# The 16 step-size columns of a hybrid layer's input projection: tokens become the stationary operand instead of the weights

## What was changed

The dt tile is computed the other way round: for each block of 128 tokens the tokens' hi or lo part is the stationary operand (128 x 128) and the weights' 16 columns move, so that the result has 128 tokens on partitions and 4 x 16 values along the free axis. The first two token blocks stand where the first half of the tile stood, the last two where the second half stood. VectorE scales the result by per-token columns into the buffer "dt", the four transposes and their semaphore go away, the bias is added in place, and the pieces of the softplus chain and of the cumulative sums get earlier places in the order.

```diff
@@ -1517,8 +1517,18 @@
             if j and self.t0 + j > 1:
                 pe.wait_ge(Z.evacuated, self.t0 + j - 1)
             pe.wait_ge(R.split, n + 1)
-            width = 16 if name == "dt" else P
-            for k in range(KT):
+            if name == "dt":
+                for t in range(LT):
+                    tok, o = slice(t * P, (t + 1) * P), out[:, 16 * t:16 * t + 16]
+                    if t == 2:
+                        yield at + 1
+                    for k in range(KT):
+                        hi, lo = self.H.pair[0][:, k, tok], self.H.pair[1][:, k, tok]
+                        w = slice(k * P, k * P + 16)
+                        pe.matmul(o, hi, R.hi[:, s, w], start=k == 0, stop=False)
+                        pe.matmul(o, hi, R.lo[:, s, w], start=False, stop=False)
+                        mm = pe.matmul(o, lo, R.hi[:, s, w], start=False, stop=k == KT - 1)
+            for k in range(KT if name != "dt" else 0):
                 if k == 4:
                     yield at + (0.5 if j < 6 else 1)
                 if j == 0:
@@ -1527,11 +1537,11 @@
                     self.norm.sums(pe)
                 if j == 1 and k == 5:
                     self.norm.bring_back(pe)
-                m = slice(k * P, k * P + width)
+                m = slice(k * P, (k + 1) * P)
                 hi, lo = self.H.pair[0][:, k], self.H.pair[1][:, k]
-                pe.matmul(out[0:width], R.hi[:, s, m], hi, start=k == 0, stop=False)
-                pe.matmul(out[0:width], R.hi[:, s, m], lo, start=False, stop=False)
-                mm = pe.matmul(out[0:width], R.lo[:, s, m], hi, start=False, stop=k == KT - 1)
+                pe.matmul(out, R.hi[:, s, m], hi, start=k == 0, stop=False)
+                pe.matmul(out, R.hi[:, s, m], lo, start=False, stop=False)
+                mm = pe.matmul(out, R.lo[:, s, m], hi, start=False, stop=k == KT - 1)
             mm.then_inc(R.product, 1)
 
     def tiles_scalar(self, act):
@@ -1582,8 +1592,9 @@
                 self.norm.ready(dve)
             ps = self.bank(1 - j % 2)
             if name == "dt":
-                self.wait(dve, "head_sums", 5)
-                dve.tensor_tensor(self.sq[0:16], ps[0:16], rstd[0:16], ALU.mult).then_inc(Z.evacuated, 1)
+                cols = K["rstd_cols"][:, 0:LT].unsqueeze(2).broadcast_to([P, LT, 16])
+                dve.tensor_tensor(self.dt[:], ps[:, 0:LT * 16].rearrange("p (t h) -> p t h", t=LT), cols,
+                                  ALU.mult).then_inc(Z.evacuated, 1)
             else:
                 if 0 <= m < 8:
                     if m >= 2:
@@ -1872,15 +1883,10 @@
 
     def ssd_tensor(self, pe):
         Z, on, K = self.Z, self.on, self.Z.K
-        yield 2.4
-        pe.wait_ge(Z.evacuated, self.t0 + 7)
+        yield 3.2
+        self.wait(pe, "dt_ready", 1)
         self.wait(pe, "q_root", 1)
         o = self.bank(BANK_AUX)
-        for t in range(LT):
-            mm = pe.transpose(o[:, 16 * t:16 * t + 16], self.sq[0:16, t * P:(t + 1) * P], K["ident"][0:16, 0:16])
-        mm.then_inc(on["dt_turned"], 1)
-        yield 3.9
-        self.wait(pe, "dt_ready", 1)
         for n, (table, d) in enumerate((("le", 0), ("ge", 1), ("gt", 0), ("lt", 1))):
             out = o[:, 64 * (n // 2):64 * (n // 2) + 64].rearrange("p (t h) -> p t h", t=LT)[:, :, 8 * d:8 * d + 8]
             pe.matmul(out, K[table], self.ap[:, :, 32 * d:32 * d + 8], start=True, stop=True)
@@ -1888,7 +1894,7 @@
             out = o[:, 128:192].rearrange("p (t h) -> p t h", t=LT)[:, :, 8 * d:8 * d + 8]
             mm = pe.matmul(out, K["ones"], self.ap[:, :, 32 * d:32 * d + 8], start=True, stop=True)
         mm.then_inc(on["aux_ready"], 1)
-        yield 4.6
+        yield 3.9
         self.aux_room(pe, 1)
         o = self.bank(BANK_AUX)
         for t in range(LT):
@@ -2003,18 +2009,18 @@
 
     def ssd_scalar(self, act):
         Z, on, K = self.Z, self.on, self.Z.K
-        yield 3.0
+        yield 2.6
         act.activation(self.ea[:], self.c("a_log", self.layer), ACT.Exp).then_inc(on["dt_log"], 1)
         self.wait(act, "dt_abs", 1)
         act.activation(self.dta[:], self.dta[:], ACT.Exp, scale=-1.0).then_inc(on["dt_log"], 1)
         self.wait(act, "dt_log", 2)
         act.activation(self.dta[:], self.dta[:], ACT.Ln, bias=1.0).then_inc(on["dt_log"], 1)
-        yield 4.3
+        yield 3.6
         self.wait(act, "aux_ready", 1)
         act.activation(self.csl[:].rearrange("p a b -> p (a b)"), self.bank(BANK_AUX)[:, 0:64], ACT.Copy, scale=-1.0)
         act.activation(self.wdec[:].rearrange("p n a b -> p (n a b)"), self.bank(BANK_AUX)[:, 64:192],
                        ACT.Exp).then_inc(on["aux_free"], 1)
-        yield 4.9
+        yield 4.2
         self.wait(act, "aux_ready", 2)
         act.activation(self.rows[0:64], self.bank(BANK_AUX)[0:64], ACT.Copy).then_inc(on["rows_hi"], 1)
         for g in range(2):
@@ -2069,14 +2075,13 @@
     def ssd_vector(self, dve):
         Z, on, K, c = self.Z, self.on, self.Z.K, self.c
         step = self.chain(dve, "dt_step")
-        yield 2.8
+        yield 2.4
         bias = c("dt_bias", self.layer).unsqueeze(1).broadcast_to([P, LT, 16])
         step.step(dve.memset(self.ap[:], 0.0))
-        self.wait(dve, "dt_turned", 1)
-        raw = self.bank(BANK_AUX)[:, 0:64].rearrange("p (t h) -> p t h", t=LT)
-        step.step(dve.tensor_tensor(self.dt[:], raw, bias, ALU.add))
+        dve.wait_ge(Z.evacuated, self.t0 + 7)
+        step.step(dve.tensor_tensor(self.dt[:], self.dt[:], bias, ALU.add))
         dve.scalar_tensor_tensor(self.dta[:], self.dt[:], -1.0, self.dt[:], ALU.mult, ALU.max).then_inc(on["dt_abs"], 1)
-        yield 3.6
+        yield 2.9
         self.wait(dve, "dt_log", 3)
         step.step(dve.scalar_tensor_tensor(self.dt[:], self.dt[:], 0.0, self.dta[:], ALU.max, ALU.add))
         for d in range(2):
@@ -2084,7 +2089,7 @@
             last = dve.scalar_tensor_tensor(self.ap[:, :, 32 * d:32 * d + 8], self.dt[:, :, 8 * d:8 * d + 8], -1.0, ea,
                                             ALU.mult, ALU.mult)
         last.then_inc(on["dt_ready"], 1)
-        yield 5.1
+        yield 4.4
         self.wait(dve, "rows_hi", 1)
         dve.tensor_tensor(self.rows[64:128], self.bank(BANK_AUX)[0:64], self.rows[0:64].bitcast(F32),
                           ALU.subtract).then_inc(on["rows_lo"], 1)
```

More of the change, by code:

```diff
@@ L1387 @@
               "mixed": STEPS, "sum_inverted": STEPS, "token_rows": STEPS, "out_turned": 16, "out_hi": 16, "out_lo": 16,
-              "pads": 1, "first_tap": 8, "tap": 24, "conv_done": 8, "conv_silu": 2, "z_silu": 1, "dt_abs": 1, "dt_turned": 1,
+              "pads": 1, "first_tap": 8, "tap": 24, "conv_done": 8, "conv_silu": 2, "z_silu": 1, "dt_abs": 1,
               "dt_log": 3, "dt_step": 3, "dt_ready": 1, "rows_hi": 1, "rows_lo": 1, "aux_ready": 16, "aux_free": 16,
```

## The computation

```python
for i in range(DEPTH):                      # DEPTH = 2, D_MODEL = 1024, SEQ = 512
    h = rms_norm(x, norm_mix_w[i])
    proj = jnp.einsum("bld,de->ble", h, w_in[i])
    q, k, v, z, xbc_raw, dt_raw = jnp.split(proj, split_at, axis=-1)   # dt_raw: 512 x 16
    ...
    ssd_out = ssd_mixer(z, xbc_raw, dt_raw, conv_w[i], conv_b[i], dt_bias[i], a_log[i],
                        d_skip[i], ssd_norm_w[i])
# in ssd_mixer
dt = jax.nn.softplus(dt_raw.astype(jnp.float32).reshape(b, l, 2, SSD_HEADS)
                     + dt_bias.astype(jnp.float32))
a = -jnp.exp(a_log.astype(jnp.float32))
# in ssd_chunked: cumulative sums of dt * a inside chunks of 128 tokens
ac = (dt * a).reshape(b, nc, CHUNK, g, r)
a_cs = jnp.cumsum(ac, axis=2)
```

## Baseline

| | before |
|---|---|
| median of 3 runs | 3523.76 us (3521.79 to 3532.71) |
| profiled execution, its own time | 3523.76 us |
| profiled execution, span | 3522.0 us |
| mean granted TensorE clock | 0.947 |
| TensorE matmuls busy | 3216.1 us (91%), 16222 instructions |
| TensorE weight loads | 2564.5 us (73%), 16222 instructions |
| VectorE busy | 1865.2 us (53%) |
| ScalarE busy | 1111.9 us (32%) |

### One profiled run, no edit

The page is one execution under the profiler, slowest core; times in us unless marked ns, Lnnn a source line. Parts: engine busy times, 40 slices in busy tenths (PEclk is TensorE's granted clock), DMA queues, the critical chain, the costliest instruction groups (busy, mean ns, idle before and its releaser), DMA issues. The chain is left out here.

```text
span 3522.0 us, 40239 instructions
## 1 busy us (share of the span) xinstructions
PE 3216.1 (91%) x16222; PEld 2564.5 (73%) x16222; DVE 1865.2 (53%) x2909; ACT 1111.9 (32%) x1672; POOL 100.9 (3%) x78
## 2 busy tenths in 40 slices
PE   7989999999799999699784869999999779999998
PEld 5667888876578888588562438888888654489897
DVE  5745766757457777564465325542554223356464
ACT  4433322334433222333251013221222233333232
POOL 0030000000310000000000010000000000000000
PEclk9988999999889999899896889999999889999999
DMA  3100544411005554211000021221122110032222
GB/s 119 48 25 31 191 149 163 159 66 50 25 25 185 187 173 163 74 66 60 30 1 22 38 78 60 66 66 59 62 69 81 34 54 1 1 114 95 92 93 87
DMA packets 74228, 278.43 MB, mean 79 GB/s; under 512 B 7899, under 2 KB 12507, under 8 KB 72636
## 3 DMA queue, kind: packets, MB, share of 16 engines
q1 hardware_dynamic: 74044, 275.87, 23.5%
HBM read 267.45 MB, written 8.39 MB: 78 GB/s over the span
## 5 line engine op out<-in xcount | busy, mean ns | idle before, releaser
L122 PE MATMUL banks<-normed_hi,weights_hi 128*128 128x258 f32 (+2 forms) x2672 | 866.5, 340 | 27.8 <-DVE normed_lo L971 27.8
L123 PE MATMUL banks<-normed_lo,weights_hi 128*128 128x258 f32 (+2 forms) x2672 | 891.1, 339 | 0.0
L104 ACT ACTIVATE weights_hi<-weights_raw 128x1024 fp32r<-128x1024 f32 (+3 forms) x365 | 395.8, 1084 | 1289.4 <-PE banks L125 1237.7
L125 PE MATMUL banks<-normed_hi,weights_lo 128*128 128x258 f32 (+2 forms) x2672 | 744.9, 339 | 0.0
L110 DVE TENSOR_TENSOR weights_lo<-weights_raw,weights_hi 128x1024 fp32r<-128x1024 f32 (+3 forms) x365 | 460.3, 1261 | 170.2 <-ACT weights_hi L104 166.7
L122 PEld LDWEIGHTS banks<-normed_hi,weights_hi 128*128 128x128 f32 x2672 | 506.2, 189 | 60.6 <-DVE normed_lo L971 28.4
L123 PEld LDWEIGHTS banks<-normed_lo,weights_hi 128*128 128x128 f32 x2672 | 505.1, 189 | 59.4
L125 PEld LDWEIGHTS banks<-normed_hi,weights_lo 128*128 128x128 f32 x2672 | 479.3, 189 | 89.4
L123 PE MATMUL banks<-hidden_lo,weights_hi 128*128 128x512 f32 (+1 forms) x880 | 325.2, 370 | 0.0
L122 PE MATMUL banks<-hidden_hi,weights_hi 128*128 128x512 f32 (+1 forms) x880 | 317.0, 369 | 0.0
L125 PE MATMUL banks<-hidden_hi,weights_lo 128*128 128x512 f32 (+1 forms) x880 | 294.0, 366 | 0.0
(11 more groups left out here) (359 smaller groups left out, 4247.0 us busy)
## 6 DMA issues: line engine op xcount, KB each, us to landing
weights_raw<-in_w_up SPq DMA_DIRECT2D x176, 512.0 KB, 3.5
ada_tiles<-in_ada SPq DMA_DIRECT2D x96, 512.0 KB, 3.6
weights_raw<-in_w_down SPq DMA_DIRECT2D x64, 704.0 KB, 4.0
weights_raw<-in_w_in SPq DMA_DIRECT2D x67, 512.0 KB, 3.5
weights_raw<-in_w_out SPq DMA_DIRECT2D x32, 512.0 KB, 3.4
x_kept<-x SPq DMA_DIRECT2D x2, 3072.0 KB, 10.9
x<-x_kept SPq DMA_DIRECT2D x1, 3072.0 KB, 10.2
weights_raw<-in_mla_down SPq DMA_DIRECT2D x6, 512.0 KB, 3.4
```

The lines of the kernel that those rows point to most:

```text
L104: act.activation(self.hi[:, n % 2, 0:w], self.raw[:, n % 2, 0:w], ACT.Copy).then_inc(self.high_ready, 1)
L122: pe.matmul(out, self.hi[:, s, m], xh, start=k == 0, stop=False)
L123: pe.matmul(out, self.hi[:, s, m], xl, start=False, stop=False)
L125: mm = pe.matmul(out, self.lo[:, s, m], xh, start=False, stop=k == kt - 1)
```

## A guess before measuring

TensorE was taken to bound the stretch around the step-size tile. Its halves' terms gave +4.3 to +6.9 us per layer, +9 to +14 us in all; the prediction took +8 us: 3532 us, range 3524 to 3547.

## On the chip

Change in run time: +0.82%.

| | before | after |
|---|---|---|
| median | 3524.02 us (3516.84 to 3532.71, 6 runs) | 3551.72 us (3547.63 to 3556.78, 6 runs) |
| ratio | | 1.0082, 95% interval 1.0065 to 1.0098: slower |
| profiled execution, span | 3522.0 us | 3560.5 us |
| mean granted TensorE clock | 0.947 | 0.938 |
| TensorE matmuls busy | 3216.1 us | 3255.2 us |

The profiled execution after the change took 3562.29 us, more than any of the six timed ones, so its span shows a larger loss (38.5 us) than the medians do (27.7 us).

What follows compares the result with a forecast made beforehand.

Steps and rivals of the forecast that it cites:

- TensorE as the limit, and a gap that absorbs nothing: Around the step-size tile TensorE bounds; its one gap, 1.86 us, does not absorb TensorE time added ahead of the swap.
- The price of a narrow matmul: Step-size tile: 0.10 us each at full clock, read from the head sums, 4.8 us per half; doubled at low clock.
- The clock in the first half and around it: Step-size tile: first half at full clock, +2.1 us; low clock for most of the second half, +2.6 to +5.2 us.
- The sum: Both halves of the step-size tile together: +4.3 to +6.9 us per layer, +9 to +14 us in all; +8 taken.
- strongest rival: Low clock through both halves into the next tile: 19.2 us against 7.1, +12 us a layer, 3548 us; no separate chance.
- the likeliest case: Whole kernel: 3532 us, +8 us, with the low clock charged to most of the tile's second half.
- What was expected to change nothing: Removed: four small transposes, 0.42 us, and some 0.5 us of VectorE nothing waits for; earlier softplus chain without TensorE waiter.

## Review

### Why the prediction was wrong

It forecast 3532 us (3524 to 3547) and gave 0.41 to a slowdown of over 0.3%; the kernel took 3551.72 us, 27.7 us more than before (ratio 1.0082, interval 1.0065 to 1.0098).

**Main cause.** Narrow matmuls, 16 columns behind each 128x128 weight load, brought TensorE's clock from 1.00 (2.4 GHz) to 0.5 (1.2 GHz) inside the tile's first half, with no gap in TensorE's work, and it stayed there over the rest of the tile and its neighbours. In the first layer the touched stretches (the tile's two halves, the head sums, swap and scores around them, and the first half of the next projection tile) grew by 15.44 us. At full clock the 96 new matmuls would cost 96 x 0.111 = 10.7 us and the 24 old ones 2 x 2.73 = 5.5 us: +5.2 us of work. With the low clock that they brought about the new ones took 17.3 us (6.92 + 10.34): +6.6 us. The head sums, swap, scores and the next tile's first half, whose instructions hadn't changed, ran at the low clock too: 2.81 + 1.31 + 1.23 = +5.3 us. The old tile had itself lost 1.7 us to the low clock, in its second half (4.44 against 2.73 us). So the clock is 10.2 of 15.4 us (6.6 + 5.3 - 1.7). In the second layer the clock fell later, 4.8 us after the first narrow matmul instead of 3.4, and the same stretches grew by 13.8 us; over both layers the clock is some 19 of 29.3 us.

That it is the columns and not the loads, the count or the place shows in two pairs of runs. With 128 moving columns in the same 96 matmuls at the same places, the first half ran at 1.00 in both layers, and the touched stretches grew by 23.5 us over both layers instead of 29.3. With all 96 in one stretch, 128 columns ran at 1.00 throughout in 10.7 us, 16 columns fell to 0.5 inside it and took 16.9 us (16.0 in the second layer), and the two layers lost 18.3 and 33.4 us.

**TensorE as the limit, and a gap that absorbs nothing: right.** The gap ahead of the first attention scores went from 1.86 to 1.45 us only, while the work ahead of it grew by 4.19 us.

**The price of a narrow matmul: nearly right.** It was read from the head sums (two columns) as 0.10 us at full clock and doubled to 0.20 us at the low one; measured were 0.111 and 0.213 us, and the same two prices for 128 columns, with the weight loads busy for 3.40 of 3.40 us at full clock: the load sets it. The Trainium skill, "TensorE: Matmul & The Clock Gate", section "LDWEIGHTS (loading the stationary operand)", gives a load as its columns divided by 1.2, in ns; as an estimate 128 columns are 107 ns. This trace agrees at full clock (0.111 us) and shows twice that at the low clock (0.213 us).

**The clock in the first half and around it: the step that failed.** The sum took the first half at full clock (+2.1 us; it was +4.19 in the first layer and +2.97 in the second), charged the low clock to most of the second half alone, where the kernel before had it already (+2.6 to +5.2 us; it was +5.9, with the whole half at the low clock), and charged nothing to the neighbours, which cost 5.3 and 4.9 us. The neighbours, 10.3 us over both layers, are the largest part that it missed. As its strongest rival it had a low clock through both halves and into the next tile, 96 x 0.20 = 19.2 us, +12 us a layer and 3548 us, and put it beside the likeliest case instead of making it that; its range ended at 3547. That this rival's time came within 4 us is partly luck: its +12 us was the tile's alone, which grew by 10.1 and 8.9 us, and the neighbours, which it didn't price, made up for the excess. A slip added to the miss: the sum's terms gave 9 to 14 us over both layers, and it took 8. Its clock of 0.72 for the second layer also covers 1.7 us of other work; the old half itself ran at 0.61, as in the first layer.

The same page of the Trainium skill, in "Part 1: The HAM clock gate (the "warmup" mystery)", says that a clock gate follows how busy the engine has been and that this gate has two levels. The two levels are in this trace (1.00 and 0.50). Busy time as the profile counts it doesn't tell them apart here: the fall came with TensorE issuing without a gap, 3.50 of 3.50 us busy at a clock of 0.51.

**What was expected to change nothing.** Four transposes (0.42 us) and some VectorE time went away unnoticed. The earlier places of the softplus chain changed nothing in the time: with the old places put back the kernel took 3559.40 us (1.0078 of before, 1.0053 to 1.0102). The prediction said that nothing on TensorE waits for the chain; with the earlier places the weight loads of the cumulative sums did, 1.0 us over both layers.

**What stays open.** What TensorE must do to keep its clock isn't settled. Four narrow matmuls behind each wide one still brought it down (3568.09 us), and 128 columns held a clock that was up but didn't lift one that was down (0.50 through the second half). With all 96 of 128 columns in one stretch the clock fell right behind them in the second layer, and behind the next gap in the first. The moment of the fall differed between the layers of one execution (3.4 and 4.8 us after the first narrow matmul), and with the softplus chain at its old places the clock was up again behind the gap in the first layer, for some 2 us. What decides these moments was not tried.

### What to carry to other kernels

Making the larger operand stationary to save a transpose turns streaming into weight loads: 24 matmuls of 512 columns (0.23 us each) became 96 of 16 columns at 0.11 us, more time even at full clock. Price such a stretch at the low clock and add its neighbours, because the clock stayed down here until wide matmuls had run (with one exception, of some 2 us); the neighbours paid 5.3 us of 15.4. Where narrow matmuls are unavoidable, more columns may cost nothing: 16 and 128 both took 0.111 us at full clock and 0.213 us at the low one, and padding to 128 gave 5.8 us back in the touched stretches here.

### What the runs showed of the hardware that was not expected

The clock fell on an engine that had no gap before the fall: at 65.3 us in the changed kernel, at 64.15 us with one wide matmul among five, at about 66.1 us with all narrow ones in one stretch. Adding work made a kernel faster: eight times the moving columns, 3544.78 us against 3551.72 (1.0048 of the kernel before against 1.0082).

A stage that the change doesn't touch, behind the two layers, took 10 us longer in one profiled execution than in the other, with the same instructions and the granted clock at 0.94 instead of 0.98; first before, then after:

```profile
2907.20:3131.10 223.90, 216.24 (x738) 113.27 (x737) 87.95 (x168) 80.20 (x167) 0.00 (x0) 0.98 0.09 30
```

```profile
2934.90:3168.80 233.90, 225.85 (x737) 116.02 (x736) 87.88 (x168) 80.02 (x167) 0.00 (x0) 0.94 0.09 29
```

Over the profiled executions the span behind the marker varied from 2452.0 to 2466.7 us without following the change: the kernel with the largest delay ahead of it had 2452.7 us. What sets it in one execution wasn't tried.
